# A two-layer hybrid trunk on eight cores: two barriers removed, weights loaded by columns, and one exponential and one cast rearranged in the scan

**Trace summary.** One profiled execution on the slowest core, in us unless ns is written; L12 is line 12 of the kernel. 1 busy time (PEld: TensorE's weight loads), 2 busy tenths in 40 slices (PEclk: granted clock), 3 DMA queues, 4 the chain that ended last, 5 costly groups with the idle time before them and its releaser, 6 DMA issues.

```text
span 2175.6 us, 44511 instructions; the slowest of 8 cores (2149.8 to 2175.6 us)
## 1 busy us (share of the span) xinstructions
PE 1604.1 (74%) x12248; PEld 896.2 (41%) x12248; DVE 1269.1 (58%) x3331; ACT 1232.0 (57%) x2615; POOL 811.7 (37%) x1167
## 2 busy tenths in 40 slices
PE   5199999997157887776578784999977267665677
PEld 1045444554034444444534332554445134443633
DVE  0146666776336667688574554467686235677455
ACT  1467777774267777677552122777756356765531
POOL 0114444455435545677200001144552223467101
PEclk9599999999578987776578997999989667766599
DMA  8523443332643443430797775233444732221757
GB/s 277 174 74 92 104 104 104 114 116 83 178 135 117 132 118 116 116 91 26 193 181 221 241 248 177 65 92 104 114 114 129 201 96 79 73 62 35 181 178 235
DMA packets 181522, 287.70 MB, mean 132 GB/s; under 512 B 28114, under 2 KB 133716, under 8 KB 176868
## 3 DMA queue, kind: packets, MB, share of 16 engines
q1 hardware_dynamic: 156996, 201.51, 32.5%
q0 software_dynamic: 24288, 83.34, 13.9%
HBM read 209.47 MB, written 85.89 MB: 136 GB/s over the span
## 4 chain that ended last, share of the span: by engine, by line
PE 42%; DMA 18%; DVE 11%; issue 11%; ACT 10%; SPq 6%; POOL 1%; DVEq 1%; ACTq 0%; POOLq 0%
PE psb L623 16%; PE psb L1858 5%; DMA work<-Ymix 5%; DMA work<-xin 4%; DMA work<-X 4%; PE psb L1282 3%; PE psb L1352 3%; ACT work L1389 3%; DMA work<-wp 3%; PE psb L1264 2%; DVE work L1473 2%; PE psb L603 1%; ACT work L678 1%; SPq L1653 1%; ACT work L670 1%
## 5 line engine op out<-in xcount | busy, mean ns | idle before, releaser
L623 PE MATMUL psb<-work 128*128 128x512 bf16 (+2 forms) x2752 | 598.6, 377 | 14.3 <-ACT work L688 14.3
L623 PEld LDWEIGHTS psb<-work 128*128 128x128 bf16 x2752 | 271.4, 99 | 318.7 <-issue 31.0
L1389 ACT ACTIVATE work<-psb 128x1024 bf16<-128x1024 f32 (+2 forms) x334 | 292.1, 902 | 49.6 <-PE psb L1264 48.0
L1264 PE MATMUL psb<-work 64*128 64x256 bf16 (+1 forms) x1324 | 134.2, 306 | 147.9 <-DMA work<-Gs 73.1
L1858 PE MATMUL psb<-work 128*128 128x512 bf16 x800 | 185.7, 387 | 0.9 <-ACT work L1874 0.9
L1591 POOL TENSOR_TENSOR work<-work 128x128 bf16<-128x128 f32 x120 | 56.5, 471 | 324.3 <-ACT work L1416 322.5
L678 ACT ACTIVATE work<-psb,keep 128x128 bf16<-128x128 f32 x488 | 174.9, 445 | 1.9 <-PE psb L603 1.9
L895 POOL TENSOR_TENSOR work<-work 128x384 f32<-128x384 f32 x54 | 58.7, 1087 | 301.5 <-DVE work L817 301.3
L1473 DVE TENSOR_TENSOR work<-work 128x512 bf16<-128x512 bf16 (+1 forms) x234 | 142.7, 635 | 35.8 <-ACT work L1389 33.3
L1874 ACT ACTIVATE work<-psb 128x1024 bf16<-128x1024 bf16 x50 | 51.1, 1024 | 191.9 <-PE psb L1845 191.9
L603 PE MATMUL psb<-keep,work 128*128 128x128 f32 x544 | 79.4, 293 | 92.9 <-ACT work L670 70.9
(11 more groups left out here) (167 smaller groups left out, 3439.8 us busy)
## 6 DMA issues: line engine op xcount, KB each, us to landing
work<-xin SPq DMA_DIRECT2D x68, 512.0 KB, 5.2
work<-X SPq DMA_DIRECT2D x50, 512.0 KB, 4.7
work<-ada_w SPq DMA_DIRECT2D x24, 1024.0 KB, 7.6
X<-work POOLq DMA_DIRECT2D x34, 512.0 KB, 6.9
work<-Aqkv SPq DMA_DIRECT2D x53, 256.0 KB, 4.4
work<-Ymix SPq DMA_DIRECT2D x50, 256.0 KB, 4.2
work<-wp SPq DMA_DIRECT2D x8, 1552.0 KB, 9.7
Gs<-work POOLq DMA_DIRECT2D x12, 1024.0 KB, 6.0
```

What stands on the lines that cost most here:

```text
L623: mm = e.matmul(ps[2 + m % 4][:, 0:hi - lo], lhsT=p.hT[i % 3][:, q, :], rhs=p.W[:, q, lo:hi], start=(q == 0), stop=(q == 7))
L1264: mm = e.matmul(bank[:, h, col:col + (hi - lo) * 128], lhsT=T[pslot(kt // 2)][j, 2 + hg, kt % 2 * 128:kt % 2 * 128 + 128], rhs=T[pslot(it. ...
L1389: e.activation(out=v.PT[b % NPT][:, :, 0:w], in_=self.ps4[:, i:i + 2, 0:w], func=AF.Exp).then_inc(t.ex.sem, 1)
```

**Starting point.**

| what | value |
|---|---|
| median of 3 runs | 2171.0 us (2162.28 to 2171.18) |
| the profiled execution, its time and its span | 2177.12 us, 2175.6 us |
| PE, DVE, ACT, POOL busy, share of the span | 74%, 58%, 57%, 37% |
| data rate and DMA share in the first of the page's 40 slices (54 us) | 277 GB/s, 8 tenths |
| prologue loads: conditioning weights (8 of the 24 of this kind), input weights, one tile of x | 8 x 1024 KB, 8 x 1552 KB, 512 KB |
| modulation: matmuls, and the last of its VectorE work | 11.96 to 41.20 us; ends at 45.06 us |
| scaling of one tile's transposes on ScalarE (chain of waits, 8 pieces) | 2.80 us |
| scan of layer 0 (580 to 1080 us): PE, ACT, POOL busy, TensorE clock | 349.22, 350.05, 273.64 us, 0.75 |
| the same stretch from 600 to 1050 us: PE L1264 idle for ACT L1389 | 44.9 us, 36 times |
| chain that ended last, whole span: PE, DMA, DVE, ACT | 42%, 18%, 11%, 10% |
| GpSimd L1591 idle for ACT L1416, from 600 to 1050 us | 172.7 us |

**Computes.**

```python
def hybrid_layer(x, ctx, c, c_ctx, norm_w, ada_w, ada_b, w_in, w_out, ...):
    shift_l, scale_l, gate_l = jnp.split(jax.nn.silu(c) @ ada_w + ada_b, 3, axis=-1)
    shift_c, scale_c, gate_c = jnp.split(jax.nn.silu(c_ctx) @ ada_w + ada_b, 3, axis=-1)
    h_l = rms_norm(x, norm_w) * (1.0 + scale_l[:, None, :]) + shift_l[:, None, :]
    h_c = rms_norm(ctx, norm_w) * (1.0 + scale_c) + shift_c
    pl = split_proj(h_l @ w_in)
    pc = split_proj(h_c @ w_in)
    a_l, a_c = gla_mixer(pl, pc, ...)       # the scan
    b_l = fourier_mix(pl['b_v'], fnet_w)
    c_l, c_c = swa_mixer(pl, pc, ...)       # banded attention
    d_l, d_c = na_mixer(pl, pc, ...)        # neighbourhood attention
    y_l = jnp.concatenate([a_l * jax.nn.silu(pl['a_g']), ...], axis=-1) @ w_out
    x = x + gate_l[:, None, :] * y_l
    ...
    return x, ctx

def gla_chunk_scan(q, k, v, log_a, s0):     # log_a = log_sigmoid(lr @ dec_w + dec_b) / 16
    def step(s, inp):
        qc, kc, vc, ac = inp
        cum = jnp.cumsum(ac, axis=2)
        inter = jnp.einsum('bhtd,bhde->bhte', qc * jnp.exp(cum), s)
        ...
        last = cum[:, :, -1:, :]
        s_new = (jnp.exp(last[:, :, 0, :])[..., None] * s
                 + jnp.einsum('bhsd,bhse->bhde', kc * jnp.exp(last - cum), vc))
        return s_new, inter + intra
```

**Patch.** The barrier behind the prologue and the one between layer 0's output projection and layer 1's projection are gone, and the buffers are laid out so that the stages on both sides don't overlap. The first three tiles of x are now loaded ahead of the conditioning weights. Layer 0's input weights come in four column blocks by GpSimd's queue, cast to bf16 on the way, from the moment the sixth block of conditioning weights has landed; the first three tiles are multiplied with each column block as it arrives, column group by column group. At the layer boundary the squares and the norm factors of layer 1's first three tiles are taken ahead of the last two tiles of the output projection. In the scan, two ScalarE exponentials with the same scale and neighbouring PSUM columns become one of 256 columns, and the bf16 copy of the decay's logarithm moves from ScalarE to GpSimd.

```diff
+NFIRST = 3
+
+
+def tiles_by_chunk(l, chunks):
+
+    k = NFIRST if l == 0 else 0
+    head = [(i, c) for c in chunks(0, 'full') for i in range(k)]
+    return head + [(i, c) for i in range(k, NTILE) for c in chunks(l, tile_class(l, i))]
+
+
+MM = [[(i,) + c for i, c in tiles_by_chunk(l, lambda l, kl: CHUNKS[kl])] for l in range(DEPTH)]
 MM_N = [{(i, c): m + 1 for m, (i, c, _, _) in enumerate(MM[l])} for l in range(DEPTH)]
-EA = [[(i, c) for i in range(NTILE) for c in ACT_EVICTS[tile_class(l, i)]] for l in range(DEPTH)]
+EA = [tiles_by_chunk(l, lambda l, kl: ACT_EVICTS[kl]) for l in range(DEPTH)]
 EA_N = [{ic: m + 1 for m, ic in enumerate(EA[l])} for l in range(DEPTH)]
+ED = [tiles_by_chunk(l, lambda l, kl: () if kl == 'far' else (3, 5)) for l in range(DEPTH)]
+ED_N = [{ic: m + 1 for m, ic in enumerate(ED[l])} for l in range(DEPTH)]
+WCOLS = ((0, 1024), (1024, 2048), (2048, 2560), (2560, PW))
...
         p.W = ar.get([128, 8, PW], BF16)
         base = ar.off
-        p.wst = ar.ring([128, PW], F32, 2)
-        m.adaw = ar.ring([128, 2048], F32, 8)
-        m.row = ar.get([2, 2048], F32)
-        ar.reset(base)
...
+        late = p.late = ar.off
...
+        ar.reset(late)
+        m.adaw = ar.ring([128, 2048], F32, 8)
+        m.row = ar.get([2, 2048], F32)
...
-        a.Eq, a.Ek, a.Eh = (ar.ring([128, 128], F32, RING) for _ in range(3))
+        a.Ek, a.EE = ar.ring([128, 128], F32, RING), ar.ring([128, 256], F32, RING)
+        a.Eq, a.Eh = [x[:, 0:128] for x in a.EE], [x[:, 128:256] for x in a.EE]
...
-        ar.reset(base)
+        ar.reset(p.late)
...
         self.sp_mod(e)
         for l in range(DEPTH):
-            if l == 0:
-                self.sp_weights(e, l)
...
+        for i in range(3):
+            e.dma_start(out=self.p.xt[i], in_=self.xin[i * 128:(i + 1) * 128, :]).then_inc(s.p_x[i].sem, 16)
         for k in range(8):
             e.dma_start(out=m.adaw[k], in_=self.L[0]['ada_w'][k * 128:(k + 1) * 128, 0:2048]).then_inc(s.m_w[k].sem, 16)
...
-    def sp_weights(self, e, l):
+    def pool_weights(self, e):
         s, p = self.s, self.p
-        for k in range(8):
-            if k >= 2:
-                e.wait_ge(s.w_act.sem, s.w_act.at(l, k - 1))
-                e.wait_ge(s.w_pool.sem, s.w_pool.at(l, k - 1))
-            e.dma_start(out=p.wst[k % 2], in_=self.L[l]['wp'][k * 128:(k + 1) * 128, :]).then_inc(s.w_ld[k % 2].sem, 16)
-        self.stage_end(e)
-
-    def act_weights(self, e, l):
-        s, p = self.s, self.p
-        for k in range(8):
-            e.wait_ge(s.w_ld[k % 2].sem, s.w_ld[k % 2].at(l, k // 2 + 1))
-            e.activation(out=p.W[:, k, 0:1792], in_=p.wst[k % 2][:, 0:1792], func=AF.Copy).then_inc(s.w_act.sem, 1)
-        self.stage_end(e)
-
-    def dve_weights(self, e, l):
-        self.stage_end(e)
-
-    def pool_weights(self, e, l):
-        s, p = self.s, self.p
-        for k in range(8):
-            e.wait_ge(s.w_ld[k % 2].sem, s.w_ld[k % 2].at(l, k // 2 + 1))
-            e.tensor_copy(out=p.W[:, k, 1792:PW], in_=p.wst[k % 2][:, 1792:PW]).then_inc(s.w_pool.sem, 1)
-        self.stage_end(e)
+        wp = self.L[0]['wp'].rearrange("(k p) c -> p k c", p=128)
+        e.wait_ge(s.m_w[5].sem, s.m_w[5].at(0, 1))
+        for j, (lo, hi) in enumerate(WCOLS):
+            e.dma_start(out=p.W[:, :, lo:hi], in_=wp[:, :, lo:hi]).then_inc(s.w_col[j].sem, 16)
...
+    def steps(self, l):
+
+        first = NFIRST if l == 0 else 0
+        for t in range(NTILE + 8):
+            if first and t == first + 3:
+                for i in range(first):
+                    yield 4, i
+                yield 5, 0
+            for k in range(9):
+                i = t - k
+                if 0 <= i < NTILE and not (i < first and (k == 4 or (k, i) == (5, 0))):
+                    yield k, i
...
+            if l == 0 and i < 3:
+                continue
+            if l > 0:
+                o = self.s.o
+                e.wait_ge(o.st[i % 3].sem, o.st[i % 3].at(l - 1, i // 3 + 1))
             e.dma_start(out=p.xt[i % 3], in_=src[i * 128:(i + 1) * 128, :]).then_inc(s.p_x[i % 3].sem, 16)
...
+    def out_stored(self, e, l):
+
+        o = self.s.o
+        for j in range(3):
+            e.wait_ge(o.st[j].sem, o.st[j].at(l, 0))
...
+    def pe_first(self, e, l):
+        s, p, ps = self.s, self.p, self.ps
+        for i in range(NFIRST):
+            for h in range(2):
+                self.wait_ht(e, l, i, h)
+        for m, (i, c, lo, hi) in enumerate(MM[l][:NFIRST * 6]):
+            if i == 0:
+                j = [a <= lo < b for a, b in WCOLS].index(True)
+                e.wait_ge(s.w_col[j].sem, s.w_col[j].at(l, 1))
+            self.bank_free(e, l, m)
+            for q in range(8):
+                mm = e.matmul(ps[2 + m % 4][:, 0:hi - lo], lhsT=p.hT[i][:, q, :], rhs=p.W[:, q, lo:hi],
+                              start=(q == 0), stop=(q == 7))
+            mm.then_inc(s.p_mm.sem, 1)
+        for i in range(NFIRST):
+            if i >= 1:
+                e.wait_ge(s.p_lre.sem, s.p_lre.at(l, i))
+            for q in range(8):
+                mm = e.matmul(ps[7][0:32, 0:128], lhsT=p.W[:, q, 3072:3104], rhs=p.hT[i][:, q, :],
+                              start=(q == 0), stop=(q == 7))
+            mm.then_inc(s.p_lr.sem, 1)
...
+                if l > 0 and i == 0:
+                    e.wait_ge(s.o.gx.sem, s.o.gx.at(l, 0))
...
+    def act_square(self, e, l, i):
+        s, p = self.s, self.p
+        st = p.st[i % 4]
+        e.wait_ge(s.p_x[i % 3].sem, s.p_x[i % 3].at(l, i // 3 + 1))
+        if i >= 1:
+            e.wait_ge(s.p_sq.sem, s.p_sq.at(l, i))
+        if i >= 4:
+            e.wait_ge(s.p_xn.sem, s.p_xn.at(l, i - 3))
+        e.activation(out=p.junk, in_=p.xt[i % 3], func=AF.Square, accum_out=st[:, 0:1]).then_inc(s.p_sq.sem, 1)
+
+    def act_first(self, e, l):
+        s, p, ps = self.s, self.p, self.ps
+        mn = MM_N[l]
+        for i, c in EA[l][:NFIRST * 5]:
+            g, i4, n4 = self.place(i)
+            b = ps[2 + (mn[i, c] - 1) % 4]
+            e.wait_ge(s.p_mm.sem, s.p_mm.at(l, mn[i, c]))
+            if c == 0:
+                op = e.activation(out=p.A[g][:, i4, :], in_=b, func=AF.Copy)
+            elif c in (1, 2):
+                op = e.activation(out=p.G[g][:, i4, (c - 1) * 512:c * 512], in_=b, func=AF.Silu)
+            elif c == 4:
+                op = e.activation(out=p.raw[i][:, 384:896], in_=b, func=AF.Copy)
+            else:
+                e.wait_ge(s.p_ed.sem, s.p_ed.at(l, ED_N[l][i, 5]))
+                op = e.activation(out=p.BV[g][:, i4, :], in_=b[:, 256:512], func=AF.Copy)
+            op.then_inc(s.p_ea.sem, 1)
...
+                if l == 0 and i == NFIRST - 1:
+                    self.dve_mod(e)
...
+        if l == 0:
+            self.pool_weights(e)
...
-                    lo, hi = (0, 128) if pr.full else (127, 128) if pr.d == 0 else (0, 1)
-                    e.activation(out=a.Eq[q][:, lo:hi], in_=zg[:, 128 + lo:128 + hi], func=AF.Exp, scale=-1.0 / 16)
                     if pr.full:
                         e.activation(out=a.Ek[q], in_=zg[:, 128:256], func=AF.Exp, scale=1.0 / 16)
-                    e.activation(out=a.Eh[q], in_=zg[:, 256:384], func=AF.Exp, scale=-1.0 / 16).then_inc(g.ee.sem, 1)
+                    elif pr.d == 1:
+                        e.activation(out=a.Eq[q][:, 0:1], in_=zg[:, 128:129], func=AF.Exp, scale=-1.0 / 16)
+                    lo = 0 if pr.full else 127 if pr.d == 0 else 128
+                    e.activation(out=a.EE[q][:, lo:256], in_=zg[:, 128 + lo:384], func=AF.Exp,
+                                 scale=-1.0 / 16).then_inc(g.ee.sem, 1)
                 if st:
                     e.wait_ge(c_.sem, ready)
-                    e.activation(out=a.gS[r], in_=a.eT[st.n % 2], func=AF.Ln, bias=1.0).then_inc(c_.sem, c_.up())
-                    if st.ring:
-                        e.wait_ge(g.zc.sem, g.zc.at(l, st.ring.n + 2))
-                    e.wait_ge(c_.sem, c_.n)
-                    e.activation(out=a.gH[r][:, 0, :], in_=a.gS[r], func=AF.Copy).then_inc(g.hi.sem, 1)
+                    e.activation(out=a.gS[r], in_=a.eT[st.n % 2], func=AF.Ln, bias=1.0).then_inc(g.hi.sem, 1)
...
+                if st.ring:
+                    e.wait_ge(g.zc.sem, g.zc.at(l, st.ring.n + 2))
+                e.tensor_copy(out=a.gH[r][:, 0, :], in_=a.gS[r]).then_inc(c_.sem, c_.up())
+                e.wait_ge(c_.sem, c_.n)
                 e.tensor_tensor(out=a.gH[r][:, 1, :], in0=a.gS[r], in1=a.gH[r][:, 0, :],
                                 op=ALU.subtract).then_inc(g.lo.sem, 1)
...
+            if not last and n == TOUT[l] - 2:
+                for i in range(NFIRST):
+                    self.act_square(e, l + 1, i)
...
+            if not last and n == TOUT[l] - 2:
+                for i in range(NFIRST):
+                    self.dve_scale_of(e, l + 1, i)
...
-        for j in range(3):
-            e.wait_ge(s.st[j].sem, s.st[j].at(l + 1, 0))
-        self.stage_end(e)
```

(100 more changed lines are left out.)

12 lines of the change are left out of this document (1 added, 11 removed).

**Effect.** The edit saved 1.2% of the run time.

| kernel | time | ratio to before, 95% interval |
|---|---|---|
| before | 2173.9 us median of 20 runs | |
| changed | 2145.9 us median of 20 runs | 0.9884 [0.9864, 0.9903] |

A forecast was written before the change was run, and what follows sets the result against it. The prediction took all three places of the change to lie on the path that sets the end. Prologue 40, layer boundary 19 and scan 20 summed to 79 us, giving 2092 us, range 2062 to 2122.

The forecast's parts named there:

- the prologue: Layer 0's start: the third tile's projection ends near 95 us instead of 140.2; 45 us gained, 40 taken.
- the boundary between the layers: Output matmuls to layer 1's transposes: of 30 us about 5 stay, some 6 lost to ScalarE's early squares; gain 19.
- the scan: 120 steps shed a 0.309 us copy and 0.2 us of exponentials on ScalarE; 0.17 us a step counted, 20 us.
- The first matmuls at about 59 us: Prologue: matmuls need the modulation (45 us, some 5 later), then three tiles of scaling at 2.8 us each.
- The third tile ends near 95: Prologue: three tiles' matmuls at some 12 us each end near 95 us; weights are in by 82 us.
- The way to a slower kernel: Column loads at 80 GB/s, third tile ends at 195 us, other gains shrink to 35: 2191 us; chance of slower 0.04.

**Why the prediction was right in direction and wrong in size.**

The forecast was 79 us: 40 from the prologue, 19 from the boundary between the layers, 20 from the scan. The kernel gained some 25 (ratio 0.9884; medians 2173.9 and 2145.9 us): 7 to 12 from the prologue, 11 to 14 from the boundary, 5 from the scan. With the 2% margin that separates faster from same, that counts as same, to which the forecast gave 0.04. **The gain comes for the most part from the two places where a barrier went (25 us less the scan's 5). Of the 54 us that are missing some 30 are the prologue's: TensorE's first projection matmuls started at 81 us instead of 59, because ScalarE, which takes its instructions in order, had to wait for loads of later tiles of x with TensorE's operands behind these waits, and behind the first three tiles the pipeline had to fill again.** Some 15 are the scan's, 5 to 8 the boundary's, where ScalarE waited for loads in the same way. With both of these waits of ScalarE taken away the kernel took 2123.1 us against 2141.8 on the same chip, so they account for some 18 us, a third of what is missing.

1. *The first matmuls at about 59 us, after the modulation and three tiles of scaling: this step failed.* They started at 81 us. The sum had the right pieces, but it left out what else ScalarE has to do in between: its program puts the squares of tiles 4, 5 and 6 between the scalings of tiles 1, 2 and 3, and those squares wait for x. ScalarE in the changed kernel in order of time (start us, us, line, [idle before, releaser]):

```profile
53.34 1.06 ACT L693 ACTIVATE work<-work 128x1024 bf16<-128x1024 f32 x1 [38.31 <-DMA work<-xin]
...
55.43 2.88 ACT L746 ACTIVATE work<-psb,keep 128x128 bf16<-128x128 f32 x8
...
65.38 1.06 ACT L693 ACTIVATE work<-work 128x1024 bf16<-128x1024 f32 x1 [7.06 <-DMA work<-xin]
...
67.47 2.88 ACT L746 ACTIVATE work<-psb,keep 128x128 bf16<-128x128 f32 x8
...
76.01 1.06 ACT L693 ACTIVATE work<-work 128x1024 bf16<-128x1024 f32 x1 [5.66 <-DMA work<-xin]
...
78.11 2.88 ACT L746 ACTIVATE work<-psb,keep 128x128 bf16<-128x128 f32 x8
```

   Each scaling (L746) follows on a square (L693) that waited for a tile of x. The first of these tiles was asked for at 17.00 us, behind the conditioning weights, and landed 36.2 us later; the others took 9.6 and 7.9 us among the input weights. They were asked for only at 55.59 and 67.63 us: x has three buffers, and each load waited until ScalarE had normed the tile that stood in its buffer. With the three tiles brought through first on every engine, and nothing else changed, the matmuls started at 60.7 us. The Trainium skill says the same of the order ("TensorE: Matmul & The Clock Gate", section "Architectural detail: the array is 16× 32×32, not 1× 128×128": ScalarE's queue is strictly first in, first out). This trace agrees. The Trainium skill also says that transfers from different issuing engines share the same DMA engines ("DMA: Bandwidth & Descriptors", section "Issuing engines are not separate DMA queues"). The 9.6 and 7.9 us of two loads issued by SyncE while GpSimd's weight loads ran, against a median of 4.0 us for that line's loads of x and X, agree with that.

2. *The third tile ends near 95 instead of 140.2, so 45 us are gained: this step failed too.* In the kernel before, the fourth tile was ready when the third ended. Now the pipeline behind the first three has to fill: in the changed kernel their last matmuls end at 117.3 us and the fourth tile's start at 126.2. Counted at the fourth tile, the 45 us shrink by 22 (late start) and 9 (refill) to 14. At the end of layer 0's projection 7 to 12 of them are seen. With the first three tiles brought through early their matmuls did end at 96.9 us, near the forecast's 95, but the refill grew to 20 us, so half of what that repair won at the start became a new wait.

3. *The boundary, 30 us of which about 5 stay and some 6 are lost, 19 gained: right in mechanism, with its loss counted too small.* The 30 us were read up to transposes at 1359.7 us, which are those of a later tile (the first start at 1351.2); but layer 1's first matmuls stood 30 us behind the output matmuls before and stand 5 behind them now, so 25 us did go there. As means of the cores the gap before the first transposes fell from 20 to 0.9 us, and layer 1's projection became 7 us shorter. But the output projection became 12.3 us longer (180.2 to 192.5), where 6 were counted for ScalarE's early squares: TensorE stood 10.96 us for the eviction behind those squares. Net 14 us instead of 19, or 11 against the kernel with the scan part alone. With the loads issued 13, 11 and 9 tiles before the end, output projection and gap were 9 us shorter.

4. *The scan: the term was mis-sized.* The forecast let 0.17 of some 0.5 us of ScalarE's relief per step reach the end, 20 us in all. Alone, the scan part gained 5 us (ratio 0.9975 [0.9952, 0.9998]). The forecast went by TensorE's waits for ScalarE, and these did fall, from 44.9 to 28.6 us in the first mix stage. What it left out is that VectorE was next: TensorE's waits for it at two places rose from 32.1 to 49.7 us. Part of this is made by the change: VectorE's mask products became longer (128x1024: 792 to 826 ns, 128x512: 530 to 588 ns) because they ran more and longer beside GpSimd's work, and with the cast left on ScalarE they were 782 and 549 ns. How much of the lost gain is this and how much is VectorE simply coming next was not separated.

5. *The way to a slower kernel did not come about.* It had the column loads at 80 GB/s, a rate that no run shows. The four blocks were issued from 32.8 us on and landed by 87.5: 12.7 MB, counted in float32 as it was read, in 55 us, 232 GB/s. They held up nothing; the 144 matmuls of the first three tiles took 33.0 us in one run.

**What to carry to other kernels.**

When a barrier goes, the next limit is the order of each engine's own instructions: look up what stands between the newly early operand and its consumer on every engine, and whether one of these instructions waits for a load that is issued behind large transfers. Count a prologue's gain at the first instruction of the steady state, not at the end of a special first group, because the pipeline behind that group must fill. Work taken off one engine pays only up to the engine that is waited for next.

**What the runs showed of the hardware beside that.**

- A cast of 343 ns, 120 times, moved from ScalarE to GpSimd, went with longer products of two SBUF operands on VectorE: 4% for 128x1024 and 8 to 12% for 128x512 (570 to 596 ns on cores 1 and 4 of two kernels, against 528 and 530). A product beside which no GpSimd instruction ran took 417 to 419 ns (128x512) or 684 to 687 ns (128x1024) in every kernel; in the kernel before those beside one took 688 and 907 ns. The Trainium skill has a rule that bears on it ("SBUF — State Buffer", section "SBUF: two separate sides": VectorE with two SBUF inputs and GpSimd reading SBUF lock a shared port pair against each other). The trace agrees in direction; no run here shows the port itself.
- The wait at the boundary cost more than its length. Behind TensorE's 10.96 us of idleness the next 32 matmuls took 9.51 us, where the same 32 took 7.07 us both with the x loads early and before the change. In the changed kernel the granted clock over these matmuls is 0.76, a mean between its two levels of 1.2 and 2.4 GHz (0.5 and 1.00); before, at the same place and without the wait, it is 1.00. The windows (span, its length, busy us of PE, PEld, DVE, ACT and POOL, granted clock, DMA share, GB/s), in the changed kernel:

```profile
1319.00:1329.00 10.00, 9.41 (x32) 3.55 (x31) 6.10 (x16) 3.80 (x5) 0.53 (x1) 0.76 0.31 71
```

  and before, at the same place:

```profile
1323.00:1330.00 7.00, 7.00 (x34) 2.97 (x31) 4.45 (x7) 1.02 (x1) 1.06 (x2) 1.00 0.53 213
```
